# Hybrid decoder trunk: own projections placed behind the third pair's index scores, and another split of the relu tiles

### What does this kernel compute?

```python
def indexer_scores(qi, ki, wi):
    s = jax.nn.relu(jnp.einsum('bqhd,bld->bqlh', qi, ki))          # 16 heads of 64
    return jnp.einsum('bqlh,bqh->bql', s, wi) * IDX_SCALE

def dsa_prompt(q, k, v, qi, ki, wi):
    ...
    def block(args):                                               # 128 queries
        scores = indexer_scores(qib, ki, wib)
        scores = jnp.where((key_pos[None, :] <= pos[:, None])[None], scores, -jnp.inf)
        _, idx = lax.top_k(scores, topk)                           # 256 keys per query
        valid = idx <= pos[None, :, None]
        return sparse_attend(qb, gather_rows(k, idx), gather_rows(v, idx), valid)
    ...

def merge(x, att_o, p, h_ml, ml_norm_w, w_out):
    a = att_o * jax.nn.silu(p['az'])
    ...
    mo = hn * jax.nn.sigmoid(p['mo']) * jax.nn.silu(p['mz'])
    return x + jnp.concatenate([a, mo], axis=-1) @ w_out
```

### Which lines change?

Three things. In the first pair (R < 72) VectorE takes three of eight relu tiles (R mod 8 of 1, 3 and 5) and ScalarE five, where it was four and four; the count that a wait needs is looked up in a table. One own matmul stands behind each step of the first pair, not five; eight behind each step of the second and third pairs (before: eight in the second, ten in the third until none were left, which came twelve steps before its end). The 312 own matmuls that are left then follow the last index sum of the third pair, with nothing between them, and ScalarE's evacuations of them follow its last relu.

```diff
--- before.py
+++ after.py
@@ -967,16 +967,18 @@
                     return msk2 if p == 2 else msk[:, p % 3, :]
 
                 def on_dve(R):
-                    return R < 72 and R % 2 == 1
+                    return R < 72 and R % 8 in (1, 3, 5)
+
+                RELU_NTH = {}
+                for on in (True, False):
+                    for n, R in enumerate([R for R in range(288) if on_dve(R) == on]):
+                        RELU_NTH[R] = n + 1
 
                 def pair_bank(R):
                     return 5 if R < 216 and R % 2 == 1 else 0
 
                 def relu_done(w, R):
-                    if on_dve(R):
-                        w.wait_ge(relu_d, R // 2 + 1)
-                    else:
-                        w.wait_ge(relu_a, R // 2 + 1 if R < 72 else R - 35)
+                    w.wait_ge(relu_d if on_dve(R) else relu_a, RELU_NTH[R])
 
                 def idx_pair(e, w, R):
                     i, kc = CHK[R // 8]
@@ -1092,10 +1094,8 @@
 
                     def own_until(R):
                         if R < 72:
-                            return 5 * (R + 1)
-                        if R < 144:
-                            return 360 + 8 * (R - 71)
-                        return min(NOWN_MM, 936 + 10 * (R - 143))
+                            return R + 1
+                        return 72 + 8 * (R - 71) if R < 216 else NOWN_MM
 
                     with nc.Block() as block:
 
@@ -1195,6 +1195,8 @@
                                 for q in range(own_until(R - 1) if R > 0 else 0, own_until(R)):
                                     own_mm(8 + q // 48, q % 48 // 16, q % 16)
                             idx_sums(e, w, 53)
+                            for q in range(own_until(215), NOWN_MM):
+                                own_mm(8 + q // 48, q % 48 // 16, q % 16)
 
                         @block.scalar
                         def _(e):
@@ -1223,6 +1225,8 @@
                                     relu_act(e, w, R)
                                 for n in range(own_until(R - 1) // 16 if R > 0 else 0, own_until(R) // 16):
                                     own_out(n)
+                            for n in range(own_until(215) // 16, 96):
+                                own_out(n)
                             e.preload_act_table_set(SET_EXP)
 
                         @block.vector
@@ -1253,7 +1257,7 @@
                                         wd_w.then_inc(e.tensor_tensor(Wd[:, 4 * half:4 * half + 4, par, g2, :], PB[u % 2].rearrange("p (t q) -> p t q", q=128),
                                                                       mskW[:, g2:g2 + 1, :].to_broadcast([128, 4, 128]), op=ALU.mult))
                             for m in range(9):
-                                for r in range(1, 8, 2):
+                                for r in (1, 3, 5):
                                     relu_dve(e, w, 8 * m + r)
                                     if r == 3 and m > 0:
                                         evac(e, w, 0, m - 1)
```

### Where does the old version spend its time?

How to read it: one execution, slowest core, us unless ns; L and a number is a source line. 1 busy time by engine, 2 the same in 40 slices (tenths; PEclk the granted TensorE clock), 3 DMA queues, 4 the chain that set the end, 5 groups by cost and what they waited for, 6 DMA issues and landing times. The chain is left out here.

```text
span 1742.8 us, 27020 instructions; the slowest of 8 cores (1730.8 to 1742.8 us)
## 1 busy us (share of the span) xinstructions
PE 1491.5 (86%) x9462; PEld 770.0 (44%) x9559; DVE 971.1 (56%) x1484; ACT 763.4 (44%) x1250; POOL 180.9 (10%) x185
## 2 busy tenths in 40 slices
PE   1389999999999999699999999958889999567966
PEld 1245555555555555364444454412234444443432
DVE  2153443544444432235589898878889930476744
ACT  2233332424333220004567666658887777320213
POOL 1000000000000000000000222200031111243040
PEclk9789999999999999799999999979999999558989
DMA  8962222142222114542233453140036100793252
GB/s 193 190 151 59 70 75 84 52 117 63 80 68 77 36 30 118 101 73 44 42 61 73 90 117 86 63 132 1 1 58 137 25 1 1 121 221 111 97 131 89
DMA packets 72261, 145.42 MB, mean 83 GB/s; under 512 B 29961, under 2 KB 47529, under 8 KB 63158
## 3 DMA queue, kind: packets, MB, share of 16 engines
q0 software_dynamic: 11616, 49.94, 17.7%
q1 hardware_dynamic: 60514, 93.75, 17.4%
HBM read 163.41 MB, written 30.20 MB: 111 GB/s over the span
## 5 line engine op out<-in xcount | busy, mean ns | idle before, releaser
L1013 ACT ACTIVATE ar<-ps 128x1024 bf16<-128x1024 f32 x252 | 257.3, 1025 | 193.1 <-PE ps L991 191.0
L1167 PE MATMUL ps<-big 128*128 128x352 bf16 (+1 forms) x1920 | 315.5, 309 | 0.1
L497 PE MATMUL ps<-W_mv,hT 128*128 128x512 bf16 x985 | 237.5, 394 | 2.2 <-issue 0.2
L1167 PEld LDWEIGHTS ps<-big 128*128 128x128 bf16 x1920 | 170.1, 97 | 129.7 <-issue 57.7
L1062 DVE TENSOR_SCALAR_CACHE_REDUCE ar<-ar,TH 128x4096 bf16<-128x4096 f32 (+2 forms) x54 | 203.4, 3766 | 4.6
L1345 ACT ACTIVATE ar<-ps 128x512 bf16<-128x512 f32 x288 | 171.6, 597 | 70.7 <-PE ps L1312 67.5
L497 PEld LDWEIGHTS ps<-W_mv,hT 128*128 128x128 bf16 x1024 | 103.5, 102 | 117.0 <-issue 16.8
L991 PE MATMUL ps<-KIT,ar 64*128 64x512 bf16 x576 | 113.7, 391 | 24.2 <-ACT ar L1013 23.1
L1311 PE MATMUL ps<-QT,big 128*128 128x512 bf16 x288 | 110.6, 384 | 17.0 <-PEq L1100 13.6
L792 DVE SCALAR_TENSOR_TENSOR big<-big,ssq 128x2048 bf16<-128x2048 f32 (+1 forms) x33 | 77.4, 2345 | 78.0 <-ACT ssq L676 64.8
L497 PE MATMUL ps<-W_mk,hT 128*128 128x512 bf16 x503 | 113.9, 379 | 0.5
(11 more groups left out here) (404 smaller groups left out, 1988.8 us busy)
## 6 DMA issues: line engine op xcount, KB each, us to landing
big<-xk SPq DMA_DIRECT2D x32, 1024.0 KB, 7.6
big<-w_own POOLq DMA_DIRECT2D x40, 512.0 KB, 5.6
ar<-xk SPq DMA_DIRECT2D x6, 1024.0 KB, 7.8
y_out<-ar SPq DMA_DIRECT2D x6, 1024.0 KB, 3.9
W_mv<-w_mv POOLq DMA_DIRECT2D x2, 2048.0 KB, 21.0
scr_h<-hT SPq DMA_DIRECT2D x8, 512.0 KB, 4.5
big<-scr_h SPq DMA_DIRECT2D x4, 1024.0 KB, 12.3
ar<-scr_m SPq DMA_DIRECT2D x16, 256.0 KB, 3.9
```

The source lines that it names most:

```text
L497: ins = e.matmul(out, lhsT=hT[:, c, hslot(s), :], rhs=wt[:, c, :], start=(c == 0), stop=(c == NCH - 1))
L1013: relu_a.then_inc(e.activation(Rb[:, R % 8, :, :], PS[:, b:b + 2, :], AF.Relu))
L1167: ins = e.matmul(bank_of(job)[:, 0:n], lhsT=Wu[:, u % NWU, c, :], rhs=hT2[:, c, t0:t0 + n], start=(c == 0), stop=(c == NCH - 1))
```

### How fast was the old version?

| what | before |
|---|---|
| time, median of 3 runs | 1742.17 us (1741.58 to 1769.43) |
| profiled execution, its own time | 1744.37 us |
| span of its slowest core | 1742.8 us (cores 1730.8 to 1742.8) |
| mean granted TensorE clock, by core | 0.934 to 0.940 |
| TensorE busy | 1491.5 us (86%) |
| VectorE busy | 971.1 us (56%) |
| ScalarE busy | 763.4 us (44%) |
| GpSimd busy | 180.9 us (10%) |

### What was predicted before the run?

The prediction took own products, then exposed loads, as the path to attention: 1151 + 17.8 = 1169 against 1152.9, 16 us later, with the attention shifting whole. It forecast 1757 us, range 1746 to 1771.

### Did it help?

Run time went up by 1.6%.

| what | before | changed |
|---|---|---|
| time, median of 4 runs | 1744.13 us (1741.58 to 1769.43) | 1851.63 us (1772.09 to 1984.45) |
| ratio that the comparison uses | | 1.0162, 95% interval 1.0133 to 1.0192 |
| profiled execution, its own time | 1744.37 us | 1832.89 us |
| span of core 2 in it | 1742.8 us | 1765.6 us |

The executions that the ratio uses took 1769.3, 1772.1 and 1773.3 us. 1.0162 is 28 us slower (23 to 33), within the 2% and worse than forecast: the middle one is just above the upper end of the forecast range (1771).

What follows compares the result with a forecast made beforehand.

Steps and rivals of the forecast that it cites:

- VectorE's earlier end gains nothing: End of the index stage: VectorE's gain is not on the path, which moves to own products and loads.
- the second selection end near 1125: VectorE's second selection, ending at 1152.4 before, would end near 1125 because the first selection starts 24 us sooner.
- The first pair at 0.96 us a step: Index steps with R < 72: relus set the limit, 0.96 us a step, 69 us for the pair.
- the last own product 26 us later: End of TensorE's own products: 787 + 69 + 249 + 46 = 1151, 26 us later than before.
- the loads land 17.8 us after the last own matmul: Loads of keys, values and gate before the attention: now exposed, landing at 1151 + 17.8 = 1169 against 1152.9.
- The forecast's own 16 us: Start of the attention: the exposed loads, ending at 1169 against 1152.9, make it 16 us later.
- the attention behind shifts whole: Attention stage after the loads: limited by TensorE and ScalarE as before, so it shifts whole.
- the lasting low clock: TensorE in the first pair: a lasting low clock would cost 15 us more.

### Why the kernel became slower, and why the forecast fell short

The own products are the projections of the core's own tokens; the first pair are the index steps with R < 72.

**The main cause: TensorE idles in the first pair, so the last own product, and with it the loads that may only start then, comes 26 us later.** From the first index step to the last own matmul TensorE needed 337.9 us before and 364.0 us after. The change takes 288 own matmuls of 0.149 us (43 us) out of the first pair, but the pair gets only 23 us shorter (95.3 to 72.2 us, from its first step to the evacuation of its last chunk), since the relus now set its pace (TensorE, which waited for none before, waits for one 36 times); 20 us of TensorE's time are lost there, 1.4 of them to a fall of its clock (last section). The other 6 us are steps without own work: before, the last twelve steps of the third pair came after the last own product and ran while the loads were under way; now they come ahead of it. Each half was run alone. With one own matmul behind a step of the first pair and none left at the end, the last own matmul came 20.6 us later than before and the kernel took 1.011 of the time (two executions). With the first pair left as it was and 24 own matmuls behind the third pair, it came 7.3 us later, at a ratio of 1.0006 (0.9967 to 1.0046). The two delays add up to 27.9 us, where the whole order with the same relu split delays it by 26.8. With three own matmuls behind a first-pair step, not one, the first pair took 4.4 us more for 21.5 us of own work, and the ratio fell from 1.0162 to 1.0056.

**The path behind it: 26 to 29 us of loads.** Keys, values and the gate (2 MB each) overwrite the buffers of the own weights, so none starts before the last own product. The first is issued 3.5 us after it, in both kernels, behind GpSimd's last gate product and its store in SyncE's queue. Attention began 27.8 us after it before the change and 25.8 us after it in the changed kernel (core 2), so the 26 us are passed on nearly whole: counted from the first index step, attention starts 25.4 us later on the mean of cores 0 to 3 (24.0 on core 2, 26.9 on core 0). With an eighth of keys and values loaded (attention then reads stale numbers), and TensorE no longer waiting for the gate, the changed kernel took 17 us less, at an unchanged last own product. That is the direct measure of what the loads cost in the changed kernel. That they cost next to nothing before is read from the trace, where the second selection ended with them; the kernel before wasn't run with short loads.

**That VectorE's earlier end gains nothing: right; why it ends earlier: only in part.** The forecast let the second selection end near 1125, since the first starts sooner. The first starts 22 us sooner and the second ends at 1116.3 instead of 1152.3, and VectorE then idles 61 us. But with the first pair thinned out and the own products packed behind the steps of the second and third pairs, the first selection also started 22 us sooner and the second ended 15 us later than before, after 48.8 us of waits for scores (11.6 before, 3.8 in the changed kernel). So it takes the own products moved behind the third pair as well. Before the change the second selection held the block's end, and freeing it could gain little, because the loads landed only 0.3 to 2.8 us before the attention began.

**The first pair at 0.96 us a step, and the last own product 26 us later: right.** Forecast were 69 us for the first pair (its 72 steps took 69.5, and 72.2 to the evacuation of its last chunk) and 364 us to the last own product (364.0 measured).

**The step that failed: that the loads land 17.8 us after the last own matmul, 9.7 us before they are needed.** The forecast took the 12.32 us of the gate's load in the timeline as its time to landing. It is the time that the issue held SyncE's queue. The view of that line gives 21.8 us from issue to landing: 1130.8 + 21.8 = 1152.6, with the attention at 1152.9. The term measures 27.5 us, not 17.8, and the slack 0.3 us, not 9.7 (25.0 to 28.0 and 0.3 to 2.8 over all cores). The Trainium skill, "Perfetto Trace Analysis", section "DMA Instruction — HWDGE (DVE, Sync)", says that for such a DMA the reported window ends when the sequencer is free again and that the data movement isn't in it; this trace agrees, with 12.3 us shown and 21.8 us to landing. With 27.5 us in its place the forecast's own sum gives 787 + 364 + 27.5 = 1178.5 for the start of the attention (1177.6 measured on core 2), 26 us later and not 16, so about 1768 us. (The forecast's own 16 us, added to 1742, make 1758 and not 1757, which changes nothing.)

**That the attention behind shifts whole: nearly.** From its first matmul to the end core 2 took 589.9 us before and 588.0 us after. From 15 executions of the kernel before to three of the changed one the mean of all cores rises from 1737.4 to 1762.6 us, 25 us, and that of the slowest core from 1744.2 to 1770.0, 26 us; the ratio's 28 us (23 to 33) agrees with both.

**The split of the relus: no effect of its own.** Alone it gave 1.0004 (0.9953 to 1.0056); the order of own products without it gave 1.0137 (1.0109 to 1.0166). It counts only where relus set the pace, and there for 0.8 us of the first pair (73.0 to 72.2).

### What carries over to other kernels?

Filler work of TensorE that is taken away from a stage limited by other engines has to be paid somewhere: fill such a stage up to the pace of the other engines (here three matmuls a step went in at a fifth of their price), and thin it no further. When two things end together, here the second selection and the loads, speeding up one gains next to nothing, so work out for every wait at a barrier when each of its conditions became true. Take a transfer's end from its landing, never from the length of its issue in the queue.

### What did the hardware show that was not expected?

- The time that an issue holds SyncE's queue depended on what lay ahead of it: 10.7 to 12.5 us for the gate's 2 MB load behind 4 MB of keys and values (all cores of the changed kernel; 8.8 to 12.7 before), 0.33 us on every core for the same load behind 0.5 MB. In the changed kernel it also holds the block's end and everything that SyncE issues next: the small page table load was issued at 1168.9 and VectorE had it at 1177.6, where in the kernel before, issued 21.8 us after the gate's load and not 11.3, it took 2 us.
- A first pair with little to do between the relus cost TensorE its clock for a moment. On core 0 of the changed kernel the granted clock was 0.64 over the first 7.4 us of the stage, 0.93 in the next 10 us and 1.00 from there on; from 786 to 790 us it was 0.50, the level of 1.2 GHz. Before it fell TensorE had waited 1.1 us for the stage's first step and then 0.45 us for a relu. The same pair of matmuls then takes 0.61 us instead of 0.39 us:

```profile
782.61 0.39 PE L993 MATMUL ps<-KIT,ar 64*128 64x512 bf16 x2 [1.11 <-DVE ar L1252]
...
785.09 0.61 PE L993 MATMUL ps<-KIT,ar 64*128 64x512 bf16 x2
...
791.96 0.39 PE L993 MATMUL ps<-KIT,ar 64*128 64x512 bf16 x2
```

  The clock came back to 1.00, the level of 2.4 GHz, although the stage went on with holes, so the lasting low clock that the forecast had feared (15 us) didn't come. The fall came on all eight cores of the changed kernel. With the change's order of own products and the relus split 4 to 4 it was missing on two cores of eight, and these took 68.8 us for the 72 steps, not 70.2: it costs 1.4 us. With three own matmuls behind a step the clock stayed at 1.00 in this stretch.
